# One transformer block on eight cores: the own rows loaded transposed, their roots from a product with ones, and two input tiles scaled on GpSimd

**Profile.** One profiled execution on the slowest core, in us unless ns is written; L12 is line 12 of the kernel. 1 busy time (PEld: TensorE's weight loads), 2 busy tenths in 40 slices (PEclk: granted clock), 3 DMA queues, 4 the chain that ended last, 5 costly groups with the idle time before them and its releaser, 6 DMA issues.

```text
span 251.1 us, 3014 instructions; the slowest of 8 cores (242.9 to 251.1 us)
## 1 busy us (share of the span) xinstructions
PE 228.5 (91%) x1166; PEld 188.3 (75%) x1166; DVE 167.0 (67%) x209; ACT 138.0 (55%) x168; POOL 8.0 (3%) x23
## 2 busy tenths in 40 slices
PE   7689939989999989699999799899999999999990
PEld 7467638856868789599998577688888888886870
DVE  0465470589959563604338598999988788878923
ACT  2644578616717365030536328986775776768613
POOL 1000013100000000000000101000000000000002
PEclk9999988999999999799999999999999999999997
DMA  3999999694500999954005999999999999998002
GB/s 44 300 236 269 242 384 316 164 373 167 148 22 0 257 309 355 294 207 170 0 0 158 301 316 334 350 325 318 350 348 316 360 348 329 358 335 334 12 0 84
DMA packets 12046, 59.84 MB, mean 238 GB/s; under 512 B 1856, under 2 KB 1984, under 8 KB 7168
## 3 DMA queue, kind: packets, MB, share of 16 engines
q1 hardware_dynamic: 12032, 59.65, 73.1%
HBM read 59.12 MB, written 0.52 MB: 238 GB/s over the span
## 4 chain that ended last, share of the span: by engine, by line
PE 54%; DMA 21%; DVE 9%; SPq 9%; issue 2%; ACT 2%; POOL 1%; POOLq 0%; DVEq 0%
PE PS L866 10%; PE PS L868 10%; PE PS L867 10%; DMA gu_raw<-w_gu 8%; DMA xn<-x_all 8%; PE PS L872 8%; SPq L256 5%; DMA wv<-w_v 5%; PE PS L971 4%; DVE gu_low L753 3%; PE PS L946 3%; PE PS L927 2%; SPq L246 2%; PE PS L1044 2%; DVE wo_low L747 2%
## 5 line engine op out<-in xcount | busy, mean ns | idle before, releaser
L753 DVE TENSOR_TENSOR gu_low<-gu_raw,gu_high 128x2048 fp32r<-128x2048 f32 x22 | 50.0, 2286 | 4.3 <-ACT gu_high L504 4.0
L504 ACT CAST gu_high<-gu_raw 128x2048 fp32r<-128x2048 f32 x22 | 41.9, 1914 | 13.9 <-DMA gu_raw<-w_gu 11.8
L866 PE MATMUL PS<-gu_high,h2T_hi 128*128 128x512 f32 x80 | 31.3, 391 | 1.5 <-DVE gu_low L753 1.5
L868 PE MATMUL PS<-gu_high,h2T_lo 128*128 128x512 f32 x80 | 31.2, 390 | 0.0
L867 PE MATMUL PS<-gu_low,h2T_hi 128*128 128x512 f32 x80 | 31.1, 389 | 0.0
L815 DVE TENSOR_TENSOR dn_low<-dn_raw,dn_high 128x2048 fp32r<-128x2048 f32 x11 | 25.2, 2287 | 4.6 <-ACT dn_high L522 4.6
L866 PE MATMUL PS<-xT_hi,wk_high 128*128 128x512 f32 x60 | 24.8, 414 | 1.2 <-DVE xT_lo L607 1.2
L522 ACT CAST dn_high<-dn_raw 128x2048 fp32r<-128x2048 f32 x11 | 21.1, 1916 | 8.5 <-DMA dn_raw<-w_dn 7.2
L867 PE MATMUL PS<-xT_lo,wk_high 128*128 128x512 f32 x60 | 23.8, 396 | 0.0
L868 PE MATMUL PS<-xT_hi,wk_low 128*128 128x512 f32 x60 | 23.7, 394 | 0.0
L866 PE MATMUL PS<-attT_hi,xn_hi 128*128 128x512 f32 (+2 forms) x48 | 17.5, 364 | 3.1 <-DMA wv<-w_v 2.1
(11 more groups left out here) (157 smaller groups left out, 424.0 us busy)
## 6 DMA issues: line engine op xcount, KB each, us to landing
gu_raw<-w_gu SPq DMA_DIRECT2D x22, 1024.0 KB, 18.4
dn_raw<-w_dn SPq DMA_DIRECT2D x11, 1024.0 KB, 16.1
xn<-x_all SPq DMA_DIRECT2D x8, 512.0 KB, 22.3
wo_raw<-w_out SPq DMA_DIRECT2D x4, 1024.0 KB, 12.0
xT_raw<-x_cols SPq DMA_DIRECT2D x7, 512.0 KB, 13.4
wq<-w_q SPq DMA_DIRECT2D x4, 512.0 KB, 17.2
wu<-w_u SPq DMA_DIRECT2D x4, 512.0 KB, 5.1
wv<-w_v SPq DMA_DIRECT2D x1, 2048.0 KB, 11.3
```

The lines of the kernel that those rows point to most:

```text
L504: nc.scalar.copy(gu_high[c % 2][:, ks, :], gu_raw[c % GU_SLOTS][:, ks, :]).then_inc(gu_hi, 1)
L753: nc.vector.tensor_tensor(gu_low[c % GU_SLOTS][:, ks, :], gu_raw[c % GU_SLOTS][:, ks, :], gu_high[c % 2][:, ks, :].bitcast(F32), ALU.subtr ...
L866: nc.tensor.matmul(dst, a_hi, b_hi, start=start, stop=False)
L868: return nc.tensor.matmul(dst, a_lo, b_hi, start=False, stop=stop)
```

**Timings so far.**

| | us |
|---|---|
| median of 3 runs | 253.72 (252.9 to 266.25) |
| profiled execution, its own time | 252.9 |
| span of its slowest core (core 6) | 251.1 |
| spans of the 8 cores | 242.9 to 251.1 |
| TensorE busy | 228.5 (91% of the span) |
| VectorE busy | 167.0 (67%) |
| ScalarE busy | 138.0 (55%) |
| GpSimd busy | 8.0 (3%) |
| shares of the chain that ended last | TensorE 54%, DMA 21%, VectorE 9%, sync engine's issues 9% |

**Computes.**

```python
h = rms_norm(x, norm1_g)                       # x: 1 x 1024 x 1024, float32
q, k, v, u = split(h @ w_in)                   # each 512 wide
a = diff_attention(q, k, v, lam)               # 4 heads, two softmaxes each, causal
a = rms_norm(a, subln_g) * (1 - lam0)
p = causal_multiscale_pool(u, pool_w, pool_scale)   # windows 2, 4, 8, 16 over the rows before
x = x + concat(a, p) @ w_out
h2 = rms_norm(x, norm2_g)
x = x + (silu(h2 @ w_gate) * (h2 @ w_up)) @ w_down  # inner width 2816
return rms_norm(x, final_g)
# rms_norm(x, g) = x * (mean(x * x) + 1e-5) ** -0.5 * g
```

**Patch.** The own rows are laid out transposed by the host and loaded as `[128, 8, 192]`. The gain is multiplied in at once (`hTo`), without the roots; the squares are made on ScalarE, summed over the eight blocks on VectorE, and summed over the partitions by one product with a matrix of ones, which leaves each row's sum on every partition. VectorE turns it into `ms_o` (128x192), and GpSimd takes its power of -0.5 into `rs_o`, in its program between the roots of input tiles 4 and 5 and those of tiles 6 and 7. `rs_o` is multiplied in later, when queries and pooling inputs leave PSUM, on VectorE instead of ScalarE. The sixteen transposes of the own rows go, as do the two VectorE scalings of input tiles 6 and 7, which GpSimd does. The last three steps of `keys(2, 0)` come after `spread_roots`. Some broadcasts are made by the host, and `kpos` is made by GpSimd. The wait for `wv` moves behind `att_h(2)`; the order of the output weights' high and low parts changes.

```diff
-            for j in range(2):
-                sp.dma_start(xo[0:OTILE, j, :], x_own[j * OTILE:(j + 1) * OTILE, :]).then_inc(xo_here[j], 16)
+            sp.dma_start(xo[:, :, :], x_own).then_inc(xo_here, 16)
...
-            sp.dma_start(kpos[:, :], k_pos.to_broadcast([P, SEQ])).then_inc(consts_here, 16)
...
# GpSimd
+            nc.gpsimd.memset(ones[:, :], 1.0).then_inc(ones_set, 1)
+            nc.gpsimd.iota(kpos[:, :], pattern=[[1, SEQ]], base=0, channel_multiplier=0,
+                           allow_small_or_imprecise_dtypes=True).then_inc(kpos_set, 1)
...
-            rows = slice(0, OTILE)
-            gp.wait_ge(sq_o, 1)
-            gp.wait_ge(sq_o_v, 1)
-            root(ss_o[rows, :], ms_o[rows, :], rs_o[rows, :], D, pow_o, rows)
             for ts in (slice(0, 4), slice(4, 6), slice(6, 8)):
                 gp.wait_ge(sq_x, ts.stop)
                 root(ss_x[:, ts], ms_x[:, ts], rs_x[:, ts], D, pow_x)
+                if ts.stop == 6:
+                    gp.wait_ge(ms_o_ready, 1)
+                    nc.gpsimd.tensor_tensor(rs_o[:, :], ms_o[:, :], mhalf[:, :], ALU.pow).then_inc(pow_o, 1)
+            for t in range(SPLIT, NT):
+                gp.wait_ge(pow_x, rooted(t))
+                nc.gpsimd.tensor_scalar(xn[:, t, :], xn[:, t, :], rs_x[:, t:t + 1], None, ALU.mult).then_inc(hn_late, 1)
...
# ScalarE
-            nc.scalar.activation(xo_junk[0:OTILE, :], xo[0:OTILE, 0, :], ACT.Square,
-                                 accum_out=ss_o[0:OTILE, 0:1]).then_inc(sq_o, 1)
+            nc.scalar.activation(xo_sq[:, :, :], xo[:, :, :], ACT.Square).then_inc(sq_o, 1)
...
# VectorE
+            def scaled_q(first, last):
+                ve.wait_ge(q_mm, last + 1)
+                ve.wait_ge(pow_o, 1)
+                for h in range(first, last + 1):
+                    nc.vector.tensor_tensor(runs(qT[:, h, :]), runs(bank(Q_BANK)[:, block_cols(h)]),
+                                            runs(rs_o[:, :])[:, :, HALO:SEEN], ALU.mult).then_inc(qt_ready, 1)
...
+            nc.vector.tensor_tensor(hTo[:, :, :], xo[:, :, :], g1c[:, :].rearrange("p (k o) -> p k o", o=1).to_broadcast([P, KD, OWN]),
+                                    ALU.mult).then_inc(hto_ready, 1)
+            ve.wait_ge(sq_o, 1)
+            nc.vector.reduce_sum(ss_o[:, :], xo_sq[:, :, :].rearrange("p k n -> p n k"), mybir.AxisListType.X).then_inc(sum_o, 1)
             low_wk23(2)
+            ve.wait_ge(so_mm, 1)
+            nc.vector.tensor_scalar(ms_o[:, :], bank(SO_BANK)[:, 0:OWN], 1.0 / D, NORM_EPS, ALU.mult, ALU.add).then_inc(ms_o_ready, 1)
...
-            for t in range(SPLIT, NT):
-                late_h(t)
...
# TensorE
+            def own_sums():
+                pe.wait_ge(sum_o, 1)
+                pe.wait_ge(ones_set, 1)
+                nc.tensor.matmul(bank(SO_BANK)[:, 0:OWN], ones[:, :], ss_o[:, :], start=True, stop=True).then_inc(so_mm, 1)
...
-                    if k == KD - 1:
-                        transpose_own()
...
             first_keys()
-            pe.wait_ge(hto_a, 2)
-            keys(2, 0)
-            pe.wait_ge(hto_v, 4)
+            own_sums()
+            keys(2, 0, 0, 5)
             spread_roots(0)
-            pe.wait_ge(hto_a, 4)
             spread_roots(1)
+            keys(2, 0, 5)
             queries(0)
             pe.wait_ge(rs_row_ready, 2)
-            keys(2, 1, 0, 2)
+            keys(2, 1, 0, 1)
             scores(0)
...
             att_h(0)
             att_h(1)
-            pe.wait_ge(wv_here, 16)
-            pe.wait_ge(u_ready, G)
             for d in range(2, KD):
                 z_copied(d - 2)
                 att_h(d)
+                if d == 2:
+                    pe.wait_ge(wv_here, 16)
+                    pe.wait_ge(u_ready, G)
```

More of the change, by code:

```diff
@@ L39 @@
 OWN = RUNS * SEEN
-OTILE = OWN // 2
 SPLIT = 6
@@ L50, in hybrid_block @@
 def hybrid_block(nc, x_all, x_cols, x_own, x_res, w_q, w_k01, w_k23, w_v, w_u, w_out, w_gu, w_dn, g1_col, g2, gf, lam,
-                 subln_col, pool_w, pscale_col, q_pos, k_pos, inv_count, out):
+                 subln_col, pool_w, pscale_col, q_pos, inv_count, out):
     with ExitStack() as ctx:
@@ L101, in hybrid_block @@
         kpos = at("kpos", RD + 8 * KIB, [SEQ])
-        xo_junk_v = at("xo_junk_v", RD + 12 * KIB, [D])
-        xo = at("xo", RD + 16 * KIB, [2, D])
-        xo_junk = at("xo_junk", RD + 24 * KIB, [D])
+        lam_in = at("lam_in", RD + 12 * KIB, [4, HD])
+        lam_pr = at("lam_pr", RD + 13 * KIB, [2, HD])
+        ms_o = at("ms_o", RD + 14 * KIB, [OWN])
+        ss_o = at("ss_o", RD + 15 * KIB, [OWN])
+        xo = at("xo", RD + 16 * KIB, [KD, OWN])
+        xo_sq = at("xo_sq", RD + 22 * KIB, [KD, OWN])
         attT_hi = at("attT_hi", RD, [SPLIT, H, P], F32R)
@@ L137, in hybrid_block @@
         g1c, pscale, sub_gain = tiny("g1c", KD), tiny("pscale", G), tiny("sub_gain", 2)
-        qpos, mhalf = tiny("qpos", 2), tiny("mhalf", NT)
+        qpos, mhalf = tiny("qpos", 2), tiny("mhalf", OWN)
         lam_sum, lam_exp, neg_lam = tiny("lam_sum", 2), tiny("lam_exp", 2), tiny("neg_lam", 2)
-        ss_o, ms_o, rs_o = tiny("ss_o", 2), tiny("ms_o", 2), tiny("rs_o", 2)
+        ones, rs_o = tiny("ones", P), tiny("rs_o", OWN)
         ss_x, ms_x, rs_x = tiny("ss_x", NT), tiny("ms_x", NT), tiny("rs_x", NT)
@@ L146, in hybrid_block @@
         ss_3, ms_3, rs_3 = tiny("ss_3", 3), tiny("ms_3", 3), tiny("rs_3", 2)
-        lam_at = -(-small[0] // KIB) * KIB
-        lam_in = at("lam_in", lam_at, [4, HD])
-        lam_pr = at("lam_pr", lam_at + KIB, [2, HD])
         gu_at = [RC, RB, RB + 16 * KIB, RA, RA + 16 * KIB]
@@ L168, in hybrid_block @@
         K_BANK = {(0, 0): 0, (0, 1): 1, (1, 0): 2, (1, 1): 3, (2, 0): 4, (2, 1): 5, (3, 0): 4, (3, 1): 5}
-        XO_BANK, Q_BANK, S_BANK, T_BANK = 4, 6, 0, 6
+        SO_BANK, Q_BANK, S_BANK, T_BANK = 6, 6, 0, 6
         RS_BANK, U_BANK = (7, 5), (4, 5)
@@ L181, in hybrid_block @@
         WO_PARTS = (slice(4, 6), slice(0, 2), slice(2, 4), slice(6, 8))
+        WO_AFTER = {0: (0,), 2: (1, 2), 4: (3,), 6: ()}
         LAST_PARTS = (slice(0, HALF), slice(HALF, HALF + 256), slice(HALF + 256, D))
@@ L192, in u_cols @@
             return slice(HALO - POOL_WINDOWS[g], SEEN)
-        xo_here = [sem(f"xo_here{i}") for i in range(2)]
+        xo_here, qpos_here = sem("xo_here"), sem("qpos_here")
         x_here = [sem(f"x_here{t}") for t in range(NT)]
@@ L205, in hybrid_block @@
         ident_set, mhalf_set, poolc, dvec = sem("ident_set"), sem("mhalf_set"), sem("poolc"), sem("dvec")
-        sq_o, sq_o_v, pow_o, xon_ready, xo_mm, hto_a, hto_v = (
-            sem("sq_o"), sem("sq_o_v"), sem("pow_o"), sem("xon_ready"), sem("xo_mm"), sem("hto_a"), sem("hto_v"))
+        ones_set, kpos_set = sem("ones_set"), sem("kpos_set")
+        sq_o, sum_o, so_mm, ms_o_ready, pow_o, hto_ready = (
+            sem("sq_o"), sem("sum_o"), sem("so_mm"), sem("ms_o_ready"), sem("pow_o"), sem("hto_ready"))
         sq_x, pow_x, rs_mm, rs_row_ready = sem("sq_x"), sem("pow_x"), sem("rs_mm"), sem("rs_row_ready")
@@ L269, in _ @@
                 load_xt(2 * i + 2)
-            for j in range(2):
-                sp.dma_start(xo[0:OTILE, j, :], x_own[j * OTILE:(j + 1) * OTILE, :]).then_inc(xo_here[j], 16)
+            sp.dma_start(xo[:, :, :], x_own).then_inc(xo_here, 16)
             load_wk23(2)
+            sp.dma_start(qpos[:, 0:1], q_pos).then_inc(qpos_here, 16)
             for t in range(NT):
@@ L275, in _ @@
             load_wq(0)
-            sp.dma_start(kpos[:, :], k_pos.to_broadcast([P, SEQ])).then_inc(consts_here, 16)
-            sp.dma_start(qpos[:, 0:1], q_pos).then_inc(consts_here, 16)
-            sp.dma_start(lam_in[:, :, :], lam.to_broadcast([P, 4, HD])).then_inc(consts_here, 16)
+            sp.dma_start(lam_in[:, :, :], lam).then_inc(consts_here, 16)
             sp.dma_start(sub_gain[:, 1:2], subln_col).then_inc(consts_here, 16)
@@ L283, in _ @@
             load_wq(3)
-            sp.dma_start(inv_cnt[:, :, :], inv_count.to_broadcast([P, G, P])).then_inc(inv_here, 16)
+            sp.dma_start(inv_cnt[:, :, :], inv_count).then_inc(inv_here, 16)
             sp.dma_start(pscale[:, :], pscale_col).then_inc(pool_here, 16)
@@ L308, in _ @@
             sp.wait_ge(s_read, 2 * H)
-            sp.dma_start(g2_row[:, :], g2.to_broadcast([P, D])).then_inc(g2_here, 16)
+            sp.dma_start(g2_row[:, :], g2).then_inc(g2_here, 16)
             sp.wait_ge(t_mm, 2 * H)
@@ L325, in _ @@
                     sp.wait_ge(h2_ready, 2)
-                    sp.dma_start(gf_row[:, :], gf.to_broadcast([P, D])).then_inc(gf_here, 16)
+                    sp.dma_start(gf_row[:, :], gf).then_inc(gf_here, 16)
             for i in range(2):
@@ L343, in _, with root @@
                                     base=0, pattern=[[-1, P]], channel_multiplier=1).then_inc(ident_set, 1)
+            nc.gpsimd.memset(ones[:, :], 1.0).then_inc(ones_set, 1)
+            nc.gpsimd.iota(kpos[:, :], pattern=[[1, SEQ]], base=0, channel_multiplier=0,
```

(98 more changed lines are left out.)

**Effect.** The edit cost 11.3% of the run time.

| | before | after |
|---|---|---|
| median of the runs, us | 253.3 | 283.57 |
| lowest run, us | 251.99 | 280.2 |
| span of the slowest core, us | 251.1 | 281.8 |
| spans of the 8 cores, us | 242.9 to 251.1 | 271.4 to 281.8 |

The ratio is 1.1131, with a 95% interval of 1.1091 to 1.117: 28.6 us more, or 30.3 by the medians. Some executions of both kernels are disturbed on one die or both, with a lower clock there, and the ratios leave those out, so where a median and a ratio disagree the ratio counts.

The account below looks back on a forecast made before the run. The prediction took TensorE, busy 91% of the span in fixed order, to set the pace. Its terms, 27.7 + 0.8 - 3.5 = 25 us, turned 253.7 into about 279 us, range 268 to 288.

Parts of the forecast that it names:

- The power costs about 0.42 us and 0.154 us for each column, 30 us in all: On GpSimd, the power of -0.5 over 192 columns: every added column costs the same, starting at 43.3 us, ending near 73.
- The rival, a cost that collapses on wide operands: GpSimd's power takes one or two microseconds at 192 columns; kernel 250.5 us, within 2% (chance of within 2%: 0.17).
- The roots of tiles 6 and 7 stand behind it, so the spread of the roots is 27.7 us late, near 74.2 us.: In GpSimd's program these roots follow the power and need 0.9 us more; spread_roots(1) begins near 74.2 instead of 46.5 us.
- Moved keys and slow clock add 2 us, 1.2 come back before the first scores.: On TensorE after the stop: queries 0 behind moved keys, and slow clock, add about 2 us; a vanished wait returns 1.2.
- The saved own transposes and the 4.05 us stall bring little, since the spread waits for the last input tiles.: Early on TensorE: removing the 4.05 us stall and 2.28 us of own transposes brings little of that to the end.
- About 3.5 us less, because the wait for `wv` is covered by att_h(2).: Behind att_h(1): the 2.06 us wait for wv and 1.5 us of slow clock after it go, together about 3.5 us.
- The rest of the kernel shifts as a whole.: Everything after the stop, apart from the saving behind att_h(1), only moves later, with no further gain or loss counted.

**Why the prediction was right, and which terms were off.**

The forecast was 279 us (268 to 288), slower; the kernel takes 283.57 us, 1.1131 times as long as before (1.1091 to 1.117). The main cause is one instruction: the own rows' roots, before a power over two columns on 96 partitions (0.71 us), became a power of -0.5 over 192 columns on 128 partitions, and on GpSimd that takes 31.0 us, for which TensorE stood still for 33.4 us in one piece. With this instruction alone replaced by a logarithm and an exponential on ScalarE, the kernel took 0.9946 of the time before (0.9902 to 0.999); with it alone added to the old kernel, its result unread, 1.1181 (1.1126 to 1.1237).

1. "The power costs about 0.42 us and 0.154 us for each column, 30 us in all", extrapolated from one, two and four columns. Right: 31.01 us for 192 and 15.67 us for 96 columns, 0.160 us for each. The reason given, that every added column costs the same, was more than the three rows showed: the second column added 126 ns (574 to 700), the third and fourth 168 each (to 1036), and 0.154 is their mean. That a line through such rows reached 192 columns within 1 us of the measured time was part luck; only the 96 columns, run later, show that the cost stays even. The rival, a cost that collapses on wide operands, did not happen. Section 3.1 of the Trainium skill's "GPSIMD Engine Reference" counts the cost of an elementwise GpSimd instruction by the element as well, as a loop over the elements, and has 4497 ns for an add with N=2048. This case's trace agrees on the even cost of a column. The size is another: 0.160 us a column for the power here, against 0.0022 for the add, an estimate from that page's figure.

2. "The roots of tiles 6 and 7 stand behind it, so the spread of the roots is 27.7 us late, near 74.2 us." Right: 75.05 us. (The 46.5 us that it was counted from is the start of both halves of the spread; the second half, the one that waits, began near 46.9 us, so it came 28.1 us later.) This was only half of the mechanism. With the power moved behind those roots, they were spread at 45.66 us and TensorE stopped at the first scores for the queries' roots instead: 278.62 us, a ratio of 1.1036 to the time before, only 2.4 us less by the ratios. The same long instruction stands behind both waits, and the prediction's sum held since it counted the stop once.

3. "Moved keys and slow clock add 2 us, 1.2 come back before the first scores." Nearly: the first scores moved from 52.01 to 81.81 us, 29.8 us where the steps add to 28.5. The term that was too small is this one: behind the stop the moved keys alone took 3.4 us. TensorE had done nothing for 33.4 us; during the stop the granted clock was 0.51, and 0.58 over the 4.15 us behind it, close to the lower of its two levels (1.2 and 2.4 GHz).

4. "The saved own transposes and the 4.05 us stall bring little, since the spread waits for the last input tiles." Right: in the changed kernel with ScalarE making the roots and the wait for `wv` put back as it was, TensorE waited 5.1 us for those same tile roots in one place instead, and that kernel took 1.0031 (0.999 to 1.0072) of the time before.

5. "About 3.5 us less, because the wait for `wv` is covered by att_h(2)." Right in kind, too large for the kernel's time: that move alone in the old kernel brought 2.6 us (0.9899, 0.9868 to 0.9931). Between the two profiled cores it was 3.9 us (below), but the slow clock behind the wait, 1.5 us of the term, belonged in that execution to the profiled core alone: from 100 to 150 us of the kernel before its granted clock was 0.97, and 1.00 on the other seven. It comes on some cores and not on others: in the old kernel with the lone power added, which has the same wait, the clock over the 3.5 us behind it was 0.52, 0.60 and 0.55 on three cores, after waits of 3.0, 2.5 and 2.4 us, and 1.00 on the other five, one of them after 2.8 us.

6. "The rest of the kernel shifts as a whole." This step missed: the rest does not shift as a whole, and what it adds and gives back was put at nothing. Times on TensorE of the profiled core, the slowest one (core 6 before, core 7 after):

| | before, us | after, us | later by |
|---|---|---|---|
| first scores | 52.01 | 81.81 | 29.8 |
| last transposes of attention | 92.14 | 124.08 | 31.9 |
| end part of att_h(1) | 101.03 | 132.98 | 31.9 |
| end part of att_h(2) | 108.51 | 136.60 | 28.1 |
| first product of the feed-forward part | 148.9 | 175.1 | 26.2 |
| last gate and up group | 235.4 | 262.2 | 26.8 |
| end of the span | 251.1 | 281.8 | 30.7 |

In attention 2.1 us were added: 1.34 us is a new wait of TensorE for `uT`. VectorE now multiplies the roots in, and does so behind a 1.41 us `combine`, where ScalarE copied before (timeline of the kernel after):

```profile
119.61 1.41 DVE L652 SCALAR_TENSOR_TENSOR prob<-prob,cc 128x512 f32<-128x512 f32 x2
...
120.94 0.32 DVE L611 TENSOR_TENSOR uT<-PS,rs_o 128x160 f32<-128x160 f32 x1
...
121.41 2.84 PE L958 MATMUL PS<-hTo,wu 128*128 128x192 f32 x16 [1.34 <-DVE uT L611]
```

The other 0.7 us is a step of keys that now follows the first scores instead of preceding them. Up to the feed-forward part 1.9 us came back; a wait of 1.5 us for `a_n` is gone there. It is gone in every run that has the change's new order of the output weights' parts, and there in every run with the old order; that order was not tried alone. At the end this core lost 3.9 us, and it alone waited so long: the last down weights came late for ScalarE, VectorE's `gated` stood behind them, TensorE waited, and its clock was 0.72 over the next 6 us (timeline of the kernel after).

```profile
260.30 1.91 ACT L499 CAST dn_high<-dn_raw 128x2048 fp32r<-128x2048 f32 x1 [2.66 <-DMA dn_raw<-w_dn]
...
262.24 2.29 DVE L807 TENSOR_TENSOR dn_low<-dn_raw,dn_high 128x2048 fp32r<-128x2048 f32 x1 [2.28 <-ACT dn_high L499]
...
264.98 0.44 PE L1118 MATMUL PS<-ident,gated 128*128 128x128 f32 x2 [1.95 <-DVE gated L822]
```

The other seven cores waited there for 0.7 us or less in all; their spans are shorter by 2.3 to 10.4 us. Why the weights came later on this core was not tried.

In these two profiles the steps add up: 1.3 us more than forecast at the first scores, 2.1 more in attention, 0.4 more won at the wait for `wv` (3.9 against 3.5), 1.9 won behind it, then 0.6 and 3.9 lost, together 5.6 us more than the 25 forecast, which is up to rounding the 30.7 us between the spans. By the times of the kernels the picture is simpler: the lone power added to the old kernel costs 29.9 us (0.1181 of 253.3) where the forecast has 28.5, the later wait brings 2.6 where it has 3.5, and 1.3 of the measured 28.6 us are left for all the rest, no more than the uncertainty of these ratios.

**What to carry to other kernels.**

Price an instruction on GpSimd at the width that it will have, from rows of the same operation at two or three small widths. Here each added column cost 126 to 168 ns up to four columns, and the line through them gave 30.0 us where 192 columns took 31.0; one wider row, as the 96 columns here, tells whether the line holds. Before laying data out so that every partition holds all of it, ask what each later instruction then costs per column: the transposed rows saved 16 small transposes and turned a power of 2 columns into one of 192. And when a long instruction is found, list everything that waits for it, by its result and by its place in the engine's order; moving it in the order won 2.4 us here, doing it on another engine 30 (by the ratios).

**What the hardware showed that was not expected.**

A power on GpSimd costs 0.160 us a column, while ScalarE took 0.35 and 0.36 us for a logarithm and an exponential over all 192 columns: about 44 times less. A product of a tile with one number a row is also slow there: 2861 ns over 128x1024, where VectorE took 750 ns for the same in the kernel before (groups by form, the kernel after and the one before):

```profile
L361 POOL TENSOR_SCALAR xn<-xn,rs_x 128x1024 f32<-128x1024 f32 x2 | 5.7, 2861 | 0.1
L619 DVE TENSOR_SCALAR xn<-xn,rs_x 128x1024 f32<-128x1024 f32 x2 | 1.4, 750 | 8.6 <-POOL rs_x L349 8.6
```

In the two runs with the roots on ScalarE the same instruction took 3390 to 3396 ns on every core; why is not shown. Section 4.1 of the Trainium skill's "GPSIMD Engine Reference" calls one-input operations there "roughly line-rate"; the measurement, 3.8 times VectorE's time for this form, decides. Nothing waited for it here: the scaled tiles are ready at 80.8 us and first read at 129.4 us.
